# Routing of a mixture-of-experts step: the samples' tile in second place, experts' numbers ahead of the slot marks, down weights requested with the first gates, filler products

**Profile.** How to read it: one execution, slowest core, us unless ns; L and a number is a source line. 1 busy time by engine, 2 the same in 40 slices (tenths; PEclk the granted TensorE clock), 3 DMA queues, 4 the chain that set the end, 5 groups by cost and what they waited for, 6 DMA issues and landing times. The chain is left out here.

```text
span 1156.1 us, 14976 instructions
## 1 busy us (share of the span) xinstructions
PE 1050.3 (91%) x4888; PEld 482.6 (42%) x4888; DVE 602.1 (52%) x1294; ACT 413.6 (36%) x920; POOL 125.0 (11%) x197
## 2 busy tenths in 40 slices
PE   4799999999999959979999999964999999999955
PEld 2464433344455435544444444432433333333322
DVE  2500689999899999646665133344122222222246
ACT  5421653640595532467776211120111111111113
POOL 0302000000000002530000000002011111111042
PEclk9899999999999968989999999985899999999987
DMA  9603516530500032445001021126988683776548
GB/s 342 229 12 91 219 37 255 189 109 0 110 1 1 1 92 78 138 135 129 1 1 37 19 88 58 60 89 236 372 336 332 246 294 126 271 259 249 186 169 318
DMA packets 72565, 170.81 MB, mean 148 GB/s; under 512 B 26567, under 2 KB 43063, under 8 KB 62121
## 3 DMA queue, kind: packets, MB, share of 16 engines
q1 hardware_dynamic: 57996, 122.77, 30.3%
q0 software_dynamic: 14496, 47.12, 11.3%
HBM read 237.18 MB, written 23.91 MB: 226 GB/s over the span
## 5 line engine op out<-in xcount | busy, mean ns | idle before, releaser
L1466 PE MATMUL psum<-mem 128*64 128x512 f32 x768 | 174.1, 607 | 2.4 <-DMA mem<-in_w_exp_up 1.3
L993 PE MATMUL psum<-mem 128*128 128x512 f32 (+1 forms) x384 | 150.9, 550 | 3.4 <-DMA mem<-in_w_in 2.8
L1011 PE MATMUL psum<-mem 128*128 128x512 f32 x320 | 141.1, 596 | 0.0
L1378 PE MATMUL psum<-mem 128*128 128x512 f32 x256 | 111.1, 592 | 0.7 <-issue 0.7
L993 PEld LDWEIGHTS psum<-mem 128*128 128x128 f32 x384 | 73.4, 195 | 71.8 <-issue 59.5
L1466 PEld LDWEIGHTS psum<-mem 128*64 128x64 f32 x768 | 54.2, 139 | 104.7 <-issue 100.5
L1011 PEld LDWEIGHTS psum<-mem 128*128 128x128 f32 x320 | 59.9, 190 | 78.8 <-issue 77.5
L1490 PE MATMUL psum<-mem 128*64 128x512 f32 x384 | 87.6, 598 | 2.4 <-DVE mem L2506 2.4
L2514 DVE TENSOR_TENSOR mem<-psum,mem 128x256 f32<-128x256 f32 x24 | 10.2, 424 | 149.7 <-ACT mem L1944 149.7
L2099 DVE TENSOR_SCALAR_CACHE_REDUCE marks<-mem,top_try_low 128x384 uint16<-128x384 uint16 (+2 forms) x96 | 84.5, 942 | 0.6
L2099 DVE TENSOR_SCALAR_CACHE_REDUCE marks<-mem,top_try 128x384 bf16<-128x384 bf16 (+2 forms) x90 | 79.2, 942 | 0.5
(11 more groups left out here) (396 smaller groups left out, 1368.7 us busy)
## 6 DMA issues: line engine op xcount, KB each, us to landing
mem<-in_w_exp_gate SPq DMA_DIRECT2D x48, 1024.0 KB
mem<-in_w_exp_up SPq DMA_DIRECT2D x48, 1024.0 KB
mem<-in_w_exp_down SPq DMA_DIRECT2D x48, 1024.0 KB
mem<-in_w_ada SPq DMA_DIRECT2D x24, 1024.0 KB, 14.9
y_of_slot<-mem POOLq DMA_DIRECT2D x24, 512.0 KB, 4.0
mem<-in_x_prompt SPq DMA_DIRECT2D x16, 512.0 KB, 4.9
mem<-in_w_in SPq DMA_DIRECT2D x3, 2048.0 KB, 7.9
h_rows<-mem POOLq DMA_DIRECT2D x8, 512.0 KB, 2.9
```

Of the source, the lines that this page charges most:

```text
L993: mm = pe.matmul(bank[0:rows(i), 0:width], h_t[:, k, cols(i)], w[:, k, 0:width], start=(k == 0), stop=(k == KT - 1))
L1011: mm = pe.matmul(bank[:, 0:n_t], w[:, k, c0:c0 + P], h_t[:, k, t0:t0 + n_t], start=(k == 0), stop=(k == KT - 1))
L1378: mm = pe.matmul(psum[0:r, 2 * (i % 2) + c, :], mix_t[:, k, cols(i)], w_out[:, k, c * 512:(c + 1) * 512], start=(k == 0), stop=(k == KT - 1))
L1466: mm = pe.matmul(psum[half_rows(half), 2 + u, :].rearrange("p (n f) -> p n f", n=2), x_slot_t[:, u, k, half_rows(half)], gate_up_w[2 * u + ...
```

**Old kernel.**

| what | value |
|---|---|
| median of 3 runs | 1155.92 us (1151.87 to 1157.27) |
| profiled execution: its time / its span | 1157.74 us / 1156.1 us |
| TensorE (PE) busy | 1050.3 us, 91% of the span |
| DVE, ACT, POOL busy | 52%, 36%, 11% |
| PE products of an ordinary tile's projection | 13.90 us |
| PE products of the samples' tile | 1.90 us |
| PE busy and granted clock, 700 to 740 us | 40.00 us, 1.00 |
| PE busy and granted clock, 780 to 800 us | 4.37 us, 0.50 |
| PE busy and granted clock, 800 to 820 us | 16.84 us, 0.76 |
| PE busy and granted clock, 820 to 840 us | 20.00 us, 0.89 |
| PE busy and granted clock, 900 to 1000 us | 100.00 us, 1.00 |

**Task.**

```python
    mix = jnp.concatenate([gla_output(go, gr, gla_norm_g, x.dtype), dsa_fn(dq, dk, dv, iq, ik, iw)], axis=-1)
    x = x + g_a * (mix @ w_out)                      # 1024 x 1024
    h2 = modulate(rms_norm(x, norm2_g), sh_m, sc_m)
    x = x + g_m * hmoe(h2, w_rg, b_rg, w_re, b_re, w_eg, w_eu, w_ed)

def hmoe(h, w_rg, b_rg, w_re, b_re, w_eg, w_eu, w_ed):
    ...
    p_group = jax.nn.softmax(hf @ w_rg.astype(jnp.float32) + b_rg.astype(jnp.float32), axis=-1)
    pg, grp = lax.top_k(p_group, 1)                  # the best of 4 groups
    ...
    we, ei = lax.top_k(jax.nn.softmax(le_g, axis=-1), TOP_K_IN_GROUP)   # 2 of its 4 experts
    ...
    for e in range(N_EXPERTS):
        a = jax.nn.silu(h @ w_eg[e]) * (h @ w_eu[e])
        out = out + gates[..., e:e + 1].astype(h.dtype) * (a @ w_ed[e])
```

**Change tried.** Four parts. The output stage takes its tiles in the order 0, 8, 1, ..., 7 (`OUT_ORDER`), with buffers and semaphores counted by the place in that order; DVE runs gate and modulation of one place after the other, without the exception at the end. The experts' numbers are taken out of TensorE's answer ahead of the slot marks, not behind them. The down weights of step 0 are requested right behind its gates, ahead of the wait for the first gathered rows. And `keep_clock(n)` puts n products of 128x128 with 128x512 into an unused bank of PSUM, whose result nobody reads, at three places.

```diff
+        OUT_ORDER = (0, NT, *range(1, NT))
...
-            for i in range(TILES):
-                if i < 2:
+            for p, i in enumerate(OUT_ORDER):
+                if p < 2:
                     sp.wait_ge(s_qk, len(units))
                 else:
-                    sp.wait_ge(s_x1, i - 1)
-                sp.dma_start(x_again[0:rows(i), i % 2, :], x_dram(i)).then_inc(s_x[i % 2], 16)
+                    sp.wait_ge(s_x1, p - 1)
+                sp.dma_start(x_again[0:rows(i), p % 2, :], x_dram(i)).then_inc(s_x[p % 2], 16)
...
             fetch_gate_up(0)
+            fetch_down(0)
             sp.wait_ge(s_xs[0], 16)
             for j in range(STEPS):
                 if j + 1 < STEPS:
                     fetch_gate_up(j + 1)
-                fetch_down(j)
+                if j >= 1:
+                    fetch_down(j)
...
-            def out_project(i):
+            def out_project(p):
+                i = OUT_ORDER[p]
                 r = rows(i)
-                if i >= 2:
-                    pe.wait_ge(s_x1_summed, i - 1)
-                if i == 1:
+                if p >= 2:
+                    pe.wait_ge(s_x1_summed, p - 1)
+                if p == 1:
                     pe.wait_ge(s_act_steps, OUT_PART_KEPT)
...
-            def route(i):
-                r = rows(i)
-                pe.wait_ge(s_h2, i + 1)
-                if i >= 1:
-                    pe.wait_ge(s_h2_t, i)
+            def route(p):
+                r = rows(OUT_ORDER[p])
+                pe.wait_ge(s_h2, p + 1)
+                if p >= 1:
+                    pe.wait_ge(s_h2_t, p)
...
+            def keep_clock(n):
+                for _ in range(n):
+                    pe.matmul(psum[:, 5, :], ident, const[:, 0:512], start=True, stop=True)
+
+            keep_clock(2)
             pe.wait_ge(s_pool_steps, ROUTE_TABLES)
             pe.wait_ge(s_routed, PICKED)
...
             pe.matmul(psum[0:NS, 3, 0:BLOCKS], expert_col[0:BLOCKS, 0:1].to_broadcast([BLOCKS, NS]), ident[0:BLOCKS, 0:BLOCKS],
                       start=True, stop=True).then_inc(s_ranks, 1)
+            keep_clock(3)
...
+            keep_clock(4)
             turn_x(0)
             for j in range(STEPS):
                 gate_up(j)
...
-            for i in range(NT - 1):
-                gate_add(i)
-                modulate(i)
-            gate_add(NT - 1)
-            gate_add(NT)
-            modulate(NT - 1)
-            modulate(NT)
+            for p in range(TILES):
+                gate_add(p)
+                modulate(p)
...
             step(dve.tensor_reduce(slot_pair, pick2.rearrange("p n i e -> p (n i) e"), AX.X, ALU.add))
+            dve.wait_ge(s_ranks, 3)
+            blocks = expert_f.rearrange("p h j -> p (h j)")
+            step(dve.tensor_scalar(blocks[0:1, :], psum[0:1, 3, 0:BLOCKS], float(NE - 1), None, ALU.min))
+            own.did(dve.tensor_copy(expert_i[:, :, :], expert_f[0:1, :, :]))
+            own.did(dve.tensor_tensor(is_new_i[:, :, 2:], expert_f[0:1, :, 2:], expert_f[0:1, :, 0:STEPS - 2], ALU.not_equal))
+            own.wait()
+            dve.sem_inc(s_routed, 1)
+
             step(dve.tensor_copy(pair_low_i, slot_pair))
```

More of the change, by code:

```diff
@@ L499, in hybrid_decoder_step @@
         s_routed = sem("s_routed")
-        PICKED, GROUPS_CENTRED, EXPERTS_ENDED, TOKENS_MARKED, EXPERTS_KNOWN, WEIGHTS_MARKED, SLOTS_KNOWN = 1, 2, 3, 4, 5, 6, 7
+        PICKED, GROUPS_CENTRED, EXPERTS_ENDED, EXPERTS_KNOWN, TOKENS_MARKED, WEIGHTS_MARKED, SLOTS_KNOWN = 1, 2, 3, 4, 5, 6, 7
         s_ranks = sem("s_ranks")
@@ L852, in _ @@
             pool.tensor_copy(token16, K("token_no")).then_inc(s_pool_steps, 1)
-            for i in range(TILES):
-                pool.wait_ge(s_h2, i + 1)
-                pool.dma_start(h2_dram[i * P:i * P + rows(i), :], h2[0:rows(i), i % 2, :]).then_inc(s_h2d[i % 2], 16)
+            for p, i in enumerate(OUT_ORDER):
+                pool.wait_ge(s_h2, p + 1)
+                pool.dma_start(h2_dram[i * P:i * P + rows(i), :], h2[0:rows(i), p % 2, :]).then_inc(s_h2d[p % 2], 16)
             pool.wait_ge(s_ids_known, 1)
@@ L1374, in out_project @@
                     if i == NT:
-                        mm = pe.matmul(psum[0:r, 2 * (i % 2) + c, :], K("sel4"), out_part[:, c, :], start=True, stop=True)
+                        mm = pe.matmul(psum[0:r, 2 * (p % 2) + c, :], K("sel4"), out_part[:, c, :], start=True, stop=True)
                         continue
                     for k in range(KT):
-                        mm = pe.matmul(psum[0:r, 2 * (i % 2) + c, :], mix_t[:, k, cols(i)], w_out[:, k, c * 512:(c + 1) * 512],
+                        mm = pe.matmul(psum[0:r, 2 * (p % 2) + c, :], mix_t[:, k, cols(i)], w_out[:, k, c * 512:(c + 1) * 512],
@@ L1379, in out_project @@
                                        start=(k == 0), stop=(k == KT - 1))
                 mm.then_inc(s_out_projected, 1)
-            def route(i):
-                r = rows(i)
-                pe.wait_ge(s_h2, i + 1)
-                if i >= 1:
-                    pe.wait_ge(s_h2_t, i)
+            def route(p):
[3 more added lines that the diff above has]
+                    pe.wait_ge(s_h2_t, p)
                 for k in range(KT):
-                    t = pe.transpose(psum[:, 4 + k // 4, (k % 4) * r:(k % 4 + 1) * r], h2[0:r, i % 2, k * P:(k + 1) * P], ident[0:r, 0:r])
+                    t = pe.transpose(psum[:, 4 + k // 4, (k % 4) * r:(k % 4 + 1) * r], h2[0:r, p % 2, k * P:(k + 1) * P], ident[0:r, 0:r])
@@ L1389, in route, with logit_parts @@
                 t.then_inc(s_h2_turned, 1)
[L1391 to L1395, removed]
+            def logit_parts(p):
+                r = rows(OUT_ORDER[p])
+                pe.wait_ge(s_h2_t, p + 1)
+                if p >= 2:
+                    pe.wait_ge(s_logit_parts_kept, p - 1)
                 for k in range(KT):
                     g = slice(QUAD * (k % 4), QUAD * (k % 4) + QUAD)
-                    mm = pe.matmul(psum[g, 6, (i % 2) * P:(i % 2) * P + r], w_route[:, k, :], h2_t[:, i % 2, k, 0:r], start=(k < 4), stop=(k >= 4))
+                    mm = pe.matmul(psum[g, 6, (p % 2) * P:(p % 2) * P + r], w_route[:, k, :], h2_t[:, p % 2, k, 0:r], start=(k < 4), stop=(k >= 4))
@@ L1399, in logit_parts, with logits @@
                 mm.then_inc(s_logit_parts, 1)
[L1401 to L1406, removed]
+            def logits(p):
+                r = rows(OUT_ORDER[p])
+                pe.wait_ge(s_logit_parts_kept, p + 1)
+                if p >= 2:
+                    pe.wait_ge(s_logits_kept, p - 1)
+                pe.matmul(psum[0:r, 7, (p % 2) * QUAD:(p % 2) * QUAD + 20], logit_part[:, p % 2, 0:r], K("sel4")[:, 0:20],
@@ L1884, in _, with square2 @@
                     keep_o(*o_after[m])
-            def square2(i):
+            def square2(p):
+                i = OUT_ORDER[p]
                 r = rows(i)
-                act.wait_ge(s_x1, i + 1)
+                act.wait_ge(s_x1, p + 1)
                 n = own.did(act.activation(h2_sq[0:r, :], x1[0:r, i, :], ACT.Square, accum_out=ss[0:r, i:i + 1]))
@@ L1892, in square2, with keep_h2, keep_logit_parts, keep_logits @@
                 act.activation(rstd[0:r, i:i + 1], ss[0:r, i:i + 1], ACT.Sqrt, scale=1.0 / D, bias=K("eps", r)).then_inc(s_rstd2, 1)
-            def keep_h2(i):
-                r = rows(i)
[L1896 to L1912, removed]
+            def keep_h2(p):
+                r = rows(OUT_ORDER[p])
+                act.wait_ge(s_h2_turned, p + 1)
+                if p >= 2:
+                    act.wait_ge(s_logit_parts, p - 1)
+                act.activation(h2_t[:, p % 2, :, 0:r].rearrange("p (c k) t -> p c k t", c=2),
+                               psum[:, 4:6, 0:4 * r].rearrange("p c (k t) -> p c k t", k=4), copy).then_inc(s_h2_t, 1)
+            def keep_logit_parts(p):
+                r = rows(OUT_ORDER[p])
+                act.wait_ge(s_logit_parts, p + 1)
+                if p >= 2:
+                    act.wait_ge(s_logits, p - 1)
+                act.activation(logit_part[:, p % 2, 0:r], psum[:, 6, (p % 2) * P:(p % 2) * P + r], copy).then_inc(s_logit_parts_kept, 1)
+            def keep_logits(p):
+                i = OUT_ORDER[p]
+                r = rows(i)
+                act.wait_ge(s_logits, p + 1)
+                act.activation(logit[0:r, i, :], psum[0:r, 7, (p % 2) * QUAD:(p % 2) * QUAD + 20], copy).then_inc(s_logits_kept, 1)
             for i in range(TILES + 2):
@@ L2371, in _, with gate_add @@
             own.wait()
-            def gate_add(i):
+            def gate_add(p):
+                i = OUT_ORDER[p]
                 r, g = rows(i), int(i == NT)
-                dve.wait_ge(s_out_projected, i + 1)
-                n = own.did(dve.tensor_tensor(x1[0:r, i, :].rearrange("p (c d) -> p c d", c=2), psum[0:r, 2 * (i % 2):2 * (i % 2) + 2, :],
+                dve.wait_ge(s_out_projected, p + 1)
```

(26 more changed lines are left out.)

**After the run.** Run time went up by 0.88%.

The changed kernel takes 1165.85 us (median of 8 runs, 1160.38 to 1167.84) beside 1156.43 us of the kernel before in the same comparison (8 runs, 1151.87 to 1159.07): ratio 1.0088, 95% interval 1.0061 to 1.0116. It is slower by 9.4 us; 1159 us were predicted.

The account below looks back on a forecast made before the run. TensorE was taken to set the pace where the change acts; 6 to 8.5 us lost in the output stage against 4 to 6 us gained by the second step's start made 1 to 5 us lost: 1159 us, range 1152 to 1166.

Parts of the forecast that it names:

- loss of 6 to 8.5 us in the output stage: Output stage: last full tile projected 10 to 12.5 us later, less 4 us back behind it, so 6 to 8.5 us lost.
- gain of 4 to 6 us in the routing: From the logits to the second expert step: its start was to gain 4 to 6 us in all.
- last full tile's projection: End of the output stage: the last full tile was to be projected 10 to 12.5 us later.
- the path behind it: From the last full tile to complete logits: 12 us estimated instead of 15.8, so 4 us come back.
- The wait: TensorE at tile 0's transposes in the output stage: some 6.4 us of waiting for the modulated rows.
- The half clock: TensorE after its wait at tile 0's transposes: half clock for about 5 us, costing 2 to 3 us more.
- weights by number: Routing: these weights were to be requested about 10 us after the logits instead of 15, competing less with the gather.
- gathered rows landed: Routing: the gather was to land 2 to 3 us earlier, against 0.8 us more ahead of the token marks.
- without the down weights' megabyte the second step's gates follow: Second expert step: its gate weights were to follow without that megabyte, part of the start's 4 to 6 us gain.
- The fillers: First expert step: fillers were to give back about 2.5 us of half-clock transposes and first products.

**Why the prediction was wrong.**

The forecast was 1159 us, 3 us slower, as the sum of a loss of 6 to 8.5 us in the output stage and a gain of 4 to 6 us in the routing (put as 1 to 5 us lost; the two bounds give 0 to 4.5). The measured time is 1165.85 us, 9.4 us slower (ratio 1.0088, 1.0061 to 1.0116).

**Main cause.** The samples' tile in second place. Its 1.9 us of products no longer cover the 8.2 us that tile 0's gate, norm and modulation take, TensorE works in order, and it stands idle for 6.8 us at tile 0's transposes and returns at half clock (granted 0.50 until 668 us, 1.00 from 669 us). Put into the kernel before alone, the order made it 8.8 us slower (1.0087, 1.0054 to 1.0121); taken out of the changed kernel, with the routing parts kept, it left 1155.75 us (1.0008, 0.9985 to 1.0032); and with the samples' tile first, where tile 0's own products are followed by tile 1's, the kernel took 1154.68 us (0.9999, 0.9977 to 1.0021).

**The output stage was forecast rightly.** The last full tile's projection came 11.4 us later (10 to 12.5 forecast), the path behind it got 3.4 us shorter (4), the loss is 8.0 us in the profile (6 to 8.5). The wait was 6.8 us where 6.4 was worked out. The half clock cost less than the 2 to 3 us given: it lasted some 3 us, not 5, and cost 0.9 us in the transposes and 0.5 us in the projection behind them. A wait taken too small and a clock taken too dear nearly cancelled.

**The step that failed is the routing's gain of 4 to 6 us.** It should have shown at the start of the second expert step; in the profile that start came 0.6 us later after the logits than before, and its products were used 0.2 us earlier. With the order undone the three routing parts left the time where it was. The first half of that forecast happened: weights by number requested 4.7 us earlier after the logits, gathered rows landed 1.4 us earlier (2 to 3 forecast), the first step's products used 3.9 us earlier. The second half, "without the down weights' megabyte the second step's gates follow", did not. The second step's gates are requested only when the first rows have landed, so they went out just 1.4 us earlier, and they took 18.5 us to the products' start where they had taken 16.5. TensorE, now there 3.5 us earlier, waited 5.5 us for them instead of 1.3. The wait of 1.3 us in the kernel before was the sign: TensorE already came to the second step ahead of its weights, so that coming earlier could gain nothing unless these came earlier too. The forecast had TensorE's way in its sum and not the weights'.

**What held them.** Not the down weights: requested behind the gates again, they left the gates at 18.3 us and the time at 1163.92 us. In the kernel before they were requested 2 us behind the last of the gates and not ahead of them; that they stood in the gates' way was the wrong assumption. Nor did it help to hold back the requests that follow, the second step's down weights and the fourth gather: the wait was 5.4 us, though 5.92 MB passed from the gates' request to the products instead of 6.99, as the last microseconds ran with the DMA engines nearly idle (a share of 0.06). What held the gates was above all GpSimd's third gather and row loads, 1.7 MB, asked for in the same microseconds. Asked for when the first step's products have ended, they left the gates at 12.7 us, TensorE's wait at 0.3 us, and the changed kernel at 1160.12 us, 5.7 us less than it was (ratio to the kernel before 1.0039, 1.0008 to 1.0071, against 1.0088, 1.0061 to 1.0116, so that the two intervals overlap by a little). With the row loads alone moved ahead of the gather the gates took 15.3 us. The bytes that passed in the meantime say why: 6.99 MB in the 18.5 us of the changed kernel, 5.99 MB in the 16.5 us before, 4.67 MB in the 12.7 us, all at 364 to 378 GB/s. The Trainium skill, DMA: Bandwidth & Descriptors, Issuing engines are not separate DMA queues, says that transfers started by different engines run on the same 16 DMA engines and interleave; this case's traces agree, with 12.7 us for the gates when 0.48 MB from GpSimd passed among them and 18.5 us when it was 2.21 MB.

**The forecast gain was there, but behind a second limit.** The kernel before with GpSimd's loads moved in the same way took 1155.34 us (0.9996, 0.9974 to 1.0019): its cold first step reached the second at 41 us after the logits anyhow. In the changed kernel with them moved the second step begins at 37.7 us, 4.7 us ahead of the kernel before, which is what was forecast. Both limits have to go. With that, and the samples' tile first, the kernel took 1149.68 us beside 1156.18 us (0.9973, 0.9946 to 1.0001): as a time this gain is not quite clear of no difference, and it is the profiles that show it.

**The fillers.** They shorten the way from the rows' landing to the use of the first step's products from 12.2 to 9.8 us, near the 2.5 us forecast; without them the kernel took 1164.40 us, no slower, as the wait for weights then was 1.1 us. The transposes behind 6.8 us of idle time ran at a granted clock of 0.50 and took 1.97 us; those of the first expert step, behind the fillers, ran at 1.00 and took 1.16 us. The Trainium skill, TensorE: Matmul & The Clock Gate, Part 1: The HAM clock gate, has activity as what releases the full clock, and idle time as what takes it back; these two traces agree.

**Left open.** With the fillers the gates took about 18 us, without them (in the kernel before, with the order alone, and with the fillers alone taken out) 16.1 to 16.5 us. The bytes that passed account for it, 6.8 to 7.0 MB against 5.9 to 6.0 at nearly one rate. But with the fourth gather and the next down weights held back 5.9 MB passed and still took 17.8 us; why those transfers ended so slowly (a DMA share of 0.42 and 0.06 in the last two microseconds) is open. All these stretches come from one profile of each kernel.

**What to carry to other kernels.**

A short tile covers nothing: in a stage where one tile's products hide the vector work of the tile before, put the short tile at the very front, or where the engine is idle anyway, and count what it adds there against what it frees. When a request is brought forward, ask what else is requested in the same microseconds and from which engine; loads that nobody needs yet belong behind those that the next step waits for: asking for 1.7 MB of them 8.6 us later let this kernel's second step begin 5.3 us earlier. Before an engine's way to a step is shortened, look whether it already waits there for something else. And where two engines' arrivals at a step lie a microsecond apart, speeding up one of them buys that microsecond and no more.

**What the runs showed of the hardware that was not expected.**

- How long the 4.2 MB of the second step's gates took went with all that the DMA engines carried meanwhile, whichever engine had asked for it: 6.99 MB in 18.5 us, 5.99 in 16.5, 4.67 in 12.7, at 364 to 378 GB/s. One kernel was an exception, with 5.92 MB in 17.8 us. The 5.8 us between the first and the last are 2.3 MB at such a rate, more than the 1.7 MB that were moved out of the way, since a longer stretch also lets later requests in.
- An order of two requests that differs by one microsecond moved the landing of 4.2 MB by about as much: with GpSimd's gather 1.0 us ahead of SyncE's gates the gates took 17.8 to 18.5 us in five profiles, with the two at the same moment 17.2 us in one.
- The same 64 products of the first two steps took 14.2 us in one profile and 18.2 us in another, with eight fillers ahead of them in both; the two kernels differ only in when six row loads are requested. Twelve executions of the second one fall into two groups, 1146.91 to 1151.64 us at a mean granted clock of 0.965 or 0.966, and 1156.95 to 1159.77 us at 0.960 to 0.962.
- A tile of 32 rows costs VectorE and ScalarE nearly what one of 128 rows does (1.21 against 1.23 us for the gate on VectorE, 1.06 us for the squares on ScalarE with either), and TensorE 1.9 against 13.9 us; that is why it hides nothing for its neighbour.
